# Identity and first mask of the recurrence's score blocks on VectorE in place of GpSimd

**Trace summary.** One profiled execution on the slowest core, in us unless ns is written; L12 is line 12 of the kernel. 1 busy time (PEld: TensorE's weight loads), 2 busy tenths in 40 slices (PEclk: granted clock), 3 DMA queues, 4 the chain that ended last, 5 costly groups with the idle time before them and its releaser, 6 DMA issues. The chain is left out here.

```text
span 3083.5 us, 62817 instructions
## 1 busy us (share of the span) xinstructions
PE 2859.8 (93%) x26751; PEld 2331.1 (76%) x26751; DVE 1897.7 (62%) x3016; ACT 1428.7 (46%) x2197; POOL 526.2 (17%) x482
## 2 busy tenths in 40 slices
PE   7899899998899889999889999999989977999999
PEld 2795677777778658887549999999956744678877
DVE  4941565555665257765778888888864256466652
ACT  1212555655554242221347777777734345343231
POOL 1001545545542010000010000000010045100000
PEclk9999999999999999999999999999989988999999
DMA  5553000000000277655249999999922210222222
GB/s 206 193 191 127 23 21 21 21 21 21 3 3 4 82 255 277 267 198 199 87 153 424 367 369 363 369 367 372 366 99 105 87 36 19 89 77 96 96 96 82
DMA packets 73843, 482.11 MB, mean 156 GB/s; under 512 B 11107, under 2 KB 13027, under 8 KB 32144
## 3 DMA queue, kind: packets, MB, share of 16 engines
q1 hardware_dynamic: 59360, 418.48, 36.0%
q0 software_dynamic: 11952, 51.91, 4.6%
q10 hardware_dynamic: 2304, 8.39, 0.7%
HBM read 457.20 MB, written 34.13 MB: 159 GB/s over the span
## 5 line engine op out<-in xcount | busy, mean ns | idle before, releaser
L2360 DVE TENSOR_TENSOR sb_moe_w_lo<-w_ring,sb_moe_w_hi 128x1408 fp32r<-128x1408 f32 (+1 forms) x132 | 255.3, 1934 | 69.9 <-ACT sb_moe_w_hi L2305 68.3
L2208 PE MATMUL ps<-sb_moe_w_hi,sb_x_feat_lo 128*128 128x352 f32 x832 | 273.4, 329 | 5.2 <-DVE sb_moe_w_lo L2360 5.1
L2210 PE MATMUL ps<-sb_moe_w_hi,sb_x_feat_hi 128*128 128x352 f32 x832 | 267.5, 321 | 0.0
L2209 PE MATMUL ps<-sb_moe_w_lo,sb_x_feat_hi 128*128 128x352 f32 x832 | 266.8, 321 | 0.0
L2305 ACT ACTIVATE sb_moe_w_hi<-w_ring 128x2816 fp32r<-128x2816 f32 x80 | 204.3, 2554 | 2.5 <-DMA w_ring<-w_moe_up 1.8
L2208 PE MATMUL ps<-sb_moe_w_hi,sb_hid_feat_lo 128*128 128x256 f32 x572 | 163.2, 285 | 3.9 <-DVE sb_hid_feat_lo L2491 3.9
L2208 PEld LDWEIGHTS ps<-sb_moe_w_hi,sb_x_feat_lo 128*128 128x128 f32 x832 | 156.1, 188 | 11.5 <-issue 10.4
L2210 PE MATMUL ps<-sb_moe_w_hi,sb_hid_feat_hi 128*128 128x256 f32 x572 | 161.8, 283 | 0.0
L2209 PE MATMUL ps<-sb_moe_w_lo,sb_hid_feat_hi 128*128 128x256 f32 x572 | 161.8, 283 | 0.0
L2209 PEld LDWEIGHTS ps<-sb_moe_w_lo,sb_x_feat_hi 128*128 128x128 f32 x832 | 157.0, 189 | 0.0
L2210 PEld LDWEIGHTS ps<-sb_moe_w_hi,sb_x_feat_hi 128*128 128x128 f32 x832 | 156.0, 187 | 0.0
(11 more groups left out here) (540 smaller groups left out, 7751.2 us busy)
## 6 DMA issues: line engine op xcount, KB each, us to landing
w_ring<-w_moe_up SPq DMA_DIRECT2D x67, 1408.0 KB, 8.4
sb_hm<-w_ada SPq DMA_DIRECT2D x48, 1024.0 KB, 7.1
w_ring<-w_ffn SPq DMA_DIRECT2D x22, 1024.0 KB, 4.9
w_ring<-w_up SPq DMA_DIRECT2D x22, 1024.0 KB, 4.8
sb_b_again<-w_moe_up SPq DMA_DIRECT2D x13, 1408.0 KB, 8.6
sb_hm<-w_moe_up SPq DMA_DIRECT2D x13, 1408.0 KB, 8.2
sb_t_again<-w_moe_up SPq DMA_DIRECT2D x13, 1408.0 KB, 7.7
w_ring<-w_moe_down SPq DMA_DIRECT2D x13, 1408.0 KB, 7.3
```

Source lines behind the costliest of these rows:

```text
L2208: pe.matmul(out, x_lo, w_hi, start=first, stop=False)
L2209: pe.matmul(out, x_hi, w_lo, start=False, stop=False)
L2210: return pe.matmul(out, x_hi, w_hi, start=False, stop=end)
L2360: return V.tensor_tensor(WL[:, s, w], raw[raw_at(c, i)[0]][:, w], WH[:, s, w].bitcast(F32), ALU.subtract)
```

**Timings so far.**

| | before |
|---|---|
| median of three runs | 3086.72 us |
| profiled execution, its own time | 3085.09 us |
| its span | 3083.5 us |
| busy in the span: TensorE, VectorE, ScalarE, GpSimd | 2859.8, 1897.7, 1428.7, 526.2 us |
| busy from 600 to 700 us: TensorE, VectorE, ScalarE, GpSimd | 92.24, 60.34, 58.53, 52.05 us |
| granted TensorE clock from 400 to 1000 us | 1.00 |
| first level-0 matmuls (line 1392) of the third quad in the rows below | start at 643.83 us |
| scan on VectorE (line 1588), 48 of them: min, median, max | 648, 672, 1939 ns |
| TensorE idle before line 1309, released by GpSimd's line 1211 | 9.2 us |

**Task.**

```python
def wkv7_scan(s0, r, w, kk, a, k, v):
    def step(s, inp):
        r_t, w_t, kk_t, a_t, k_t, v_t = inp
        s_kk = jnp.einsum('bhvk,bhk->bhv', s, kk_t)
        s = (s * w_t[:, :, None, :] - s_kk[..., None] * (kk_t * a_t)[:, :, None, :]
             + v_t[..., None] * k_t[:, :, None, :])
        return s, jnp.einsum('bhvk,bhk->bhv', s, r_t)
...
    for d in range(2):
        flip = flip_time if d == 1 else identity
        yc, s_ctx = wkv7_scan(zero_state, *rwkv7_dir_inputs(cx, d, flip))
        yl, _ = wkv7_scan(s_ctx, *rwkv7_dir_inputs(lat, d, flip))
```

**Change tried.** After the masked copy of a score block (`LK`), the addition of the identity (`I`) and the multiplication with the turned level-0 mask (`firstT`) are done by VectorE and no longer by GpSimd. The semaphore names move to VectorE's list, the two readers of `firstT` wait on that list, and GpSimd's `kq` gets one more wait, on its own `coefin` of the pair before. Nothing else is changed.

```diff
--- before.py
+++ after.py
@@ -1045,9 +1045,8 @@
         pe_c = self.marks("chain_pe", links)
         act_f = self.marks("front_act", following(fronts, {"trans": ["tr"], "T": ["t"]}))
         act_c = self.marks("chain_act", following(links, {"W": ["W"], "U": ["U"], "Y": ["Y"]}))
-        dve_f = self.marks("front_dve", following(fronts, {"score": ["LK"], "first": ["first"], "X": ["x"], "turn": ["turn"]}))
+        dve_f = self.marks("front_dve", following(fronts, {"score": ["LK", "I", "firstT"], "first": ["first"], "X": ["x"], "turn": ["turn"]}))
         dve_c = self.marks("chain_dve", [f"z{x[1:]}" for x in links if x[0] == "Z"])
-        pool_f = self.marks("front_pool", following(fronts, {"score": ["I", "firstT"]}))
         feats = main + late
         f_pe, f_act, f_dve, f_pool = (self.marks("feat_" + e, [x[1:] for x in feats if x[0] == c])
                                       for e, c in (("pe", "P"), ("act", "A"), ("dve", "D"), ("pool", "G")))
@@ -1153,6 +1152,7 @@
                             pool.wait_ge(s_kw[u], 32 * (p // 2 + 1))
                             if p:
                                 pool.wait_ge(f_dve.sem, f_dve.at("kkn", p - 1))
+                                pool.wait_ge(f_pool.sem, f_pool.at("coefin", p - 1))
                             return G.tensor_scalar(kq[:, :], k, par(4, p), None, ALU.mult)
                         if x == "ex0":
                             pool.wait_ge(f_dve.sem, f_dve.at("scan0.2", p))
@@ -1230,19 +1230,6 @@
                             if x[0] == "G":
                                 output(x[1:], p).then_inc(*o_pool.did(x[1:]))
                             continue
-                        head, n, lev = split(x)
-                        s, i = place(p, n)
-                        u = p % 2
-                        if head == "score":
-                            if p == 0 and n == 0:
-                                pool.wait_ge(s_diag, 2)
-                            pool.wait_ge(dve_f.sem, dve_f.at(f"LK{n}", p))
-                            M = LK[:, s, i, :, 0, :]
-                            G.tensor_tensor(M, M, id2[:, :].unsqueeze(1).broadcast_to([P, 2, CH]),
-                                            ALU.add).then_inc(*pool_f.did(f"I{n}"))
-                            pool.wait_ge(pool_f.sem, pool_f.at(f"I{n}", p))
-                            G.tensor_tensor(TB[:, s, i, :, 1, :], M, mT[:, :, :],
-                                            ALU.mult).then_inc(*pool_f.did(f"firstT{n}"))
 
                 @block.tensor
                 def _(pe):
@@ -1396,7 +1383,7 @@
                             if lev:
                                 pe.wait_ge(dve_f.sem, dve_f.at(f"turn{lev - 1}.{n}", p))
                             else:
-                                pe.wait_ge(pool_f.sem, pool_f.at(f"firstT{n}", p))
+                                pe.wait_ge(dve_f.sem, dve_f.at(f"firstT{n}", p))
                             for d in range(2):
                                 to = 256 + d * CH
                                 for hh in heads:
@@ -1637,8 +1624,15 @@
                             by = 1 if lat(n) else 2
                             V.tensor_tensor(LK[:, s, i, :, ::by, :], ps[:, i, :].rearrange("p (d o n) -> p d o n", d=2, o=4)[:, :, ::by, :],
                                             mC[:, :, ::by, :], ALU.mult).then_inc(*dve_f.did(f"LK{n}"))
+                            M = LK[:, s, i, :, 0, :]
+                            dve.wait_ge(dve_f.sem, dve_f.at(f"LK{n}", p))
+                            V.tensor_tensor(M, M, id2[:, :].unsqueeze(1).broadcast_to([P, 2, CH]), ALU.add).then_inc(*dve_f.did(f"I{n}"))
+                            if p == 0 and n == 0:
+                                dve.wait_ge(s_diag, 2)
+                            dve.wait_ge(dve_f.sem, dve_f.at(f"I{n}", p))
+                            V.tensor_tensor(TB[:, s, i, :, 1, :], M, mT[:, :, :], ALU.mult).then_inc(*dve_f.did(f"firstT{n}"))
                         elif head == "first":
-                            dve.wait_ge(pool_f.sem, pool_f.at(f"firstT{n}", p))
+                            dve.wait_ge(dve_f.sem, dve_f.at(f"firstT{n}", p))
                             V.transpose(TB[:, s, i, :, 0, :], TB[:, s, i, :, 1, :]).then_inc(*dve_f.did(x))
                         elif head == "turn":
                             dve.wait_ge(act_f.sem, act_f.at(f"t{lev}.{n}", p))
```

**Estimate beforehand.** The recurrence was taken as bound by TensorE, busy some 91% in fixed order. Losses of 36 us (28 in third quads, 1 in each of eight first quads) less about 8 gained gave 3087 + 28 = 3115; predicted 3112 us, range 3080 to 3136.

**After the run.** The edit cost 1.4% of the run time.

| | before | after |
|---|---|---|
| median of three runs, us | 3086.72 | 3128.56 (3127.84 to 3130.25) |
| ratio after to before | | 1.0135, 95% interval 1.012 to 1.015 |
| profiled execution, span, us | 3083.5 | 3128.7 |
| first to last masked copy of the recurrence (VectorE, line 1638 before, 1625 after), starts, us | 324.3 to 979.7 | 327.0 to 1031.8 |
| distance between pairs, by the start of GpSimd's product on line 1174, mean of five | 87.03 | 94.86 |

The kernel is 1.35% slower, 42 us. In the profiled executions the recurrence, from its first to its last masked copy, grew from 655.4 to 704.8 us, 49.4 us. The program behind it, which the change leaves as it was, took 2103.8 us before (979.7 to 3083.5) and 2096.9 us after, 6.9 us the other way. In the profiles of the four kernels of the experiments the same stretch took 2098.3 to 2104.4 us.

A forecast was written before the change was run, and what follows sets the result against it.

The forecast's parts named there:

- Two operations of some 0.25 us fit: In each of 96 score blocks, VectorE's 1.1 us average idle before its copy takes two more 128x128 operations without pushing TensorE.
- VectorE is held until GpSimd's operation is over: VectorE operations reading two SBUF tensors wait for GpSimd's running operation; read from a scan taking 1.93 us instead of 0.67.
- They start about 8 us earlier: GpSimd's three products behind the third quad's score blocks start about 8 us sooner, on top of that score phase.
- 3 to 5 us lost there for each of seven pairs, 28 us: In third quads, three early GpSimd products each hold VectorE up to 3.4 us, delaying the inverse; 28 us in all.
- the slack: Time to spare before the inverse's first matmul in the third quad, put at about 1.2 us.
- 1 us in each of eight first quads: In first quads GpSimd also works through the score phase; estimated loss 1 us in each of eight.
- "8 us" for the output sum and earlier inverses: Gain of about 8 us from TensorE waiting less for the summed output and from inverses starting earlier.
- the 28 us of the sum: Net loss over the recurrence: 36 us lost less about 8 us gained, added to 3087 us to give 3115 us.
- The strongest way to the other side: VectorE slips operations between GpSimd's or is not held; only 4 to 8 us gained, 3081 us; no separate chance given.

**Why the prediction was right, and where its size was off.**

**Main cause.** The kernel is 42 us slower because three GpSimd products of the next pair of heads moved 7.7 us forward, onto the score phase of the third quad, where they hold VectorE's new two-input operations for 7.0 us. TensorE then stands still for 5.3 us in each of six third quads (of its 37.3 us of waits for the first transposes, 31.9), and behind each of them its granted clock was 0.50 to 0.65 for 4 us, which costs another 2.2 us. With GpSimd made to wait for the last score block of each pair, and the operations left on VectorE, the kernel took 3088.59 us (ratio 1.0013), and TensorE's wait for the first transposes fell to 5.4 us.

**Side of the forecast and range.** Slower by over 0.5% was given 0.58, and 3112 us as the likeliest time, 3080 to 3136 the range. Measured were 3128.56 us: the sign, the mechanism and the range held, but the loss was put at 25 us and came to 42.

**"Two operations of some 0.25 us fit."** Held. Unhindered they take 0.29 us, the idle time of VectorE ahead of the masked copies fell by 56.5 us, and with GpSimd's three products held back the kernel is at 1.0013 (1.0 to 1.0026) of the time before.

**"VectorE is held until GpSimd's operation is over."** Held. It was read from one scan of 1.93 us in the kernel before, and in the changed kernel three operations of a third quad each ended 0.1 to 0.2 us behind a GpSimd product. The Trainium skill, "SBUF — State Buffer", section "Who interferes with whom", states it as a rule: a VectorE instruction with two SBUF inputs contends with a GpSimd instruction that reads SBUF, and whichever starts first has the shared ports for its whole length. By that rule, the trace agrees: 0.29 us became 1.63, 3.41 and 2.81 us. It agrees the other way round too: in both kernels GpSimd's last product of the output (128x512) took 1.87 us where another of the same shape took 1.28, and VectorE's 1.01 us two-input product was running when it began.

**"They start about 8 us earlier."** Held, 7.7 us.

**"3 to 5 us lost there for each of seven pairs, 28 us."** This is the term that was mis-sized: the price of a pair by about half, and the count of pairs the other way. The price came out at 7.8 us, by the distance of pairs (94.86 against 87.03 us). The count was six: in the first pair the three products ended at 381.84 us, ahead of the first identity at 382.33, nothing there was held, and the third quads of the first two pairs are 86.3 us apart as before. Two things were short in the price. The inverse began 5.5 us late (12.36 against 6.88 us after the quad's first masked copy), a little over the upper end: VectorE gets in once between two products, so three operations were held, one by each product, for 7.0 us, of which the slack took 1.5 (1.2 in the prediction). And the prediction had no term for the clock. Behind the idle time the granted clock was 0.50 to 0.65 for 4 us; with TensorE kept busy by seven unused products it stayed at 1.00, and the comparison gives 2.2 us for a third quad. 6 x 5.5 + 6 x 2.2 = 46 us, against 46.8 us by which the recurrence grew from the second pair's third quad to the eighth's (512.0 to 558.8 us). Of the 49.4 us of the whole recurrence, another 2.3 us stand in the first pair, ahead of its third quad. So the count of seven hid a part of the error in the price.

**"1 us in each of eight first quads", less "8 us" for the output sum and earlier inverses.** The two halves were to cancel. With the third quads' overlap taken away the kernel is 1.8 us above the time before (0 to 8 us by the interval), so the net of about zero held, and neither half was shown by itself. TensorE's wait for the summed output, 9.2 us, did go. Its wait for the bonus product rose from 7.4 to 9.9 us, and with the third quads' overlap taken away its wait for the first transposes was 5.4 us against 0.8. VectorE was held for some 2.5 us in most first quads, and no run took that away: making GpSimd wait at every score block moved the time by under 1 us, but left those holds in place.

**What stays open.** The program behind the recurrence took 6.9 us less in the changed kernel's profile than before, though no instruction there differs. It is in the measured 42 us and in no term. In the profiles of the four kernels of the experiments it took 2098.3 to 2104.4 us, so a part of the difference can be scatter; 2096.9 us is the lowest of all six. The growth of the recurrence itself, 49.4 us, is still further from the 28 us of the sum.

**The strongest way to the other side**, VectorE slipping between GpSimd's operations, happened in part: between two products one of its operations did pass, but only one, and the next was held for the whole of the following product.

**What to carry to other kernels.**

When work leaves an engine that takes its items in a fixed order, look at what stood behind it there: it now starts earlier, and the question is what it will run against. On GpSimd and VectorE, ask of each pair that may now overlap whether VectorE's operation reads two SBUF tensors; if so, and GpSimd's operation reads two as well, plan for it to last as long as the GpSimd operation under way. Here a single wait that keeps the old start brought the kernel back to 1.0013 (1.0 to 1.0026) of the time before; and one held operation was free where a queue of three was not, so hold back only as much as the slack of the phase requires. Count the places where the overlap really occurs, and ask what the clock does behind a new idle stretch: here it was 2.2 us on top of 5.5.

**What the runs showed of the hardware that was not expected.**

A GpSimd operation with one SBUF input did not hold VectorE for its whole length. From the timelines of the changed kernel, first GpSimd and then VectorE, in the first quad of a pair (line 1629 is the identity, 1633 the mask):

```profile
...
602.87 2.35 POOL L1156 TENSOR_SCALAR sb_kq<-sb_k,sb_params 128x768 f32<-128x768 f32 x1 [0.20 <-POOL sb_t L1199]
...
```

```profile
...
603.51 0.54 DVE L1629 TENSOR_TENSOR w_ring<-w_ring,sb_id_twice 128x128 f32<-128x128 f32 x1
604.09 0.29 DVE L1633 TENSOR_TENSOR sb_tb<-w_ring,sb_mask_turned 128x128 f32<-128x128 f32 x1
...
605.03 0.29 DVE L1629 TENSOR_TENSOR w_ring<-w_ring,sb_id_twice 128x128 f32<-128x128 f32 x1
...
```

The tensor_scalar runs from 602.87 to 605.22. The identity at 603.51 takes 0.54 us, 0.25 more than normal, and the mask behind it takes 0.29 us and is over at 604.38, while GpSimd is still at work for 0.8 us; the same two lengths stand in the first quads of all seven pairs that have this tensor_scalar. The Trainium skill, "SBUF — State Buffer", section "Who interferes with whom", has the one that comes second blocked for the whole instruction; in these rows the measurement differs, and it decides. The GpSimd products with two SBUF inputs in the same kernel did block VectorE to their end. Why the tensor_scalar did not is open.

The seven unused 128x512 products that one kernel added on TensorE came to 6.28 us, 0.9 us each. I had estimated 0.53 us each from a 128x512 product of the features, whose 1.10 us in the timeline was for two instructions; for the seven added products the trace has 14 instructions, two for each.
